# Gate rows taken through memory instead of by diagonal products, Ada units out of the v stage, and the last weight unit in order of tiles

## The chip, the core and the metric

One core of one Trainium2 chip runs the whole program. The metric is the time of one execution on the device, in microseconds (us). A core has five engines that work side by side and wait for one another by semaphores: PE (TensorE, matmuls; PEld is its weight load), DVE (VectorE), ACT (ScalarE), POOL (GpSimd, used here to issue DMAs) and SP (SyncE, which issues most DMAs).

## What is computed

`x` has 256 rows and D = 2048 columns. Two blocks of two layers follow each other; only what lies near the change is written out (a `silu(c)` product, "Ada", gives shift, scale and gate vectors of 2048):

```python
shift, scale, gate = split(silu(c) @ ada_w[i] + ada_b[i], 3)      # i = 0, 1; kv_shift, kv_scale likewise
h = rms_norm(x, norm_g[0]) * (1 + scale) + shift
u, v, z = split(h @ a_w_in, 3)                                    # 3 x 4096 columns
v = layer_norm(gelu(v)); mixed = spatial(v)                       # 16 groups, causal 128 x 128
x = x + gate * ((gelu(u) * mixed * silu(z)) @ a_w_out)            # layer 0: gate0
kv = ...                                                          # shared keys and values
x = x + gate * ((attention(...) * silu(z)) @ b_w_out)             # layer 1: gate1; the output
```

The vectors `gate0` and `gate1` lie along the columns of `x`, so each is needed as a row that is the same in all 128 partitions.

## The kernel before

**Units.** Every weight matrix is cut into units of 128 x 2048 fp32 (1 MB: four chunks of 128 rows by 512 columns). SP loads a unit into one of two buffers `raw` (L311), ACT copies it as fp32r into `w_hi` (`split_hi`, L797), DVE writes the rest `raw - w_hi` into `w_lo` (`split_lo`, L1278), both in two halves, and PE multiplies (L411): for each chunk and each of the two row tiles of `x` the three products hi*hi, hi*lo, lo*hi, so 24 matmuls of 512 columns a unit. Four units make a block of 512 output columns in one pair of PSUM banks; `product` in the PE program does this, and its `half_used` tells ACT that a half of a unit is done, so that `split_hi` of the unit two further on may write there. SP loads the next unit into a buffer once DVE has done both halves of it (`lo_done`).

**Ada.** The vectors shift, scale and gate need 256 Ada units of 128 x 1024 fp32 (512 KB), on DVE alone: `add_ada` (L1289) multiplies a unit by `silu(c)` and adds along the row; eight units give 4 columns of `mod` (128 x 1 each), taken by `take_ada` (L1314). SP issues one Ada load (L318) behind each weight load, from the first stage to the end of the stage in_uz (two more units, of zeros, only fill up the loop). In DVE's order the `add_ada` stands ahead of the `split_lo` of the same step.

**Stages near the change**, in order of time: out_b, two norms, in_v (the v stage, 32 units), in_uz (u and z, 64 units; DVE also normalizes v and PE mixes it), out_g (32 units, eight blocks: 4 from `xb`, 4 from `xa`), a norm (`residual_rms` on ACT, `residual_rows` on DVE), dkv, in_q and attention, then out_q (16 units, four blocks), the last stage. In out_q the blocks 0 and 1 take three units each beside the attention of the last heads, and their fourth units come after it.

**Gate rows.** After each of the first four out_g blocks and at each of the four out_q blocks, DVE's `make_diag` (L1405) writes a 128 x 512 tile with four diagonals of gate columns, PE's `spread` (L445) multiplies it by ones, which leaves 512 gate values in every partition of a bank, and ACT's `copy_row` (L1086) copies them into the tile `rows`. DVE's `add_gated` multiplies the block by `rows` (L1415) and adds it to `res` (L1420). After the last out_q block SP stores 256 x 512 values of the output (L349), as it did for each block before.

What sets the order is each engine's program, written out by hand; the loops run the same steps with register offsets.

Of the kernel before, what the change touches and what calls it, by code (L numbers as in the profile page):

```python
# [39 lines left out]
SMALLS = [("in_b", 80), ("in_uz", 16), ("out_g", 4), ("uq", 48), ("out_q", 4)]  # L40
# [89 lines left out]
ADA_UNITS = ADA_BLOCKS * 8 + 2  # L130
ADA0 = {"in_a": 0, "out_a": 4, "kv": 6, "in_b": 10, "out_b": 18, "in_v": 20, "in_uz": 24}
# [58 lines left out]
def build(nc, x, units, ada_units, vectors, tables, masks, pools, rope_2, spatial, norm_row, c_row, ln_rows, g_kr, g_qr, out):  # L190
    with ExitStack() as ctx:
# [53 lines left out]
        diag = [side_flat[:, i * NB:(i + 1) * NB] for i in range(2)]  # L245
# [42 lines left out]
        diag_ready, ws_ready = sem("diag_ready"), sem("ws_ready")  # L288
# [6 lines left out]
        held = nc.dram_tensor("held", [S, D], F32, kind="Internal").ap().rearrange("(t p) n -> p t n", p=P)  # L295
        block = ctx.enter_context(nc.Block())
# [3 lines left out]
        def _(sp):  # L300
# [33 lines left out]
            n0, pairs = n0 + 4, (ADA_UNITS - m0) // 2  # L334
            with Loop(sp, pairs) as j:
# [11 lines left out]
            for j in range(4):  # L347
# [3 lines left out]
            sp.wait_ge(stored, 4 * 16)  # L351
# [18 lines left out]


        @block.tensor
        def _(pe):
# [5 lines left out]
            def product(name, b, X, units_of=4, cols=NB, bs=0, us=0, j=0, first_group=None, chunk0=0, ahead=None,  # L379
                        qs=None, n0=None, then=None, b0=None, split=None):  # L380
# [9 lines left out]
                for n, q in enumerate(qs, n0):  # L390
                    slot = n % 2

# [48 lines left out]

            def spread(k0, d, ks=0, j=0):

                bank = use(k0, ks, j)
                pe.matmul(bank[:], ones, diag[d], start=True, stop=True).then_inc(small_done, 1)  # L445
# [189 lines left out]

            in_uz(0, None)
# [5 lines left out]
            for half, X in enumerate((xb, xa)):  # L642
                g0 = TURN0["yg"] + 8 * half
                for b in range(4):
                    product("out_g", 4 * half + b, X, first_group=None if b else g0)
                    if half == 0:
                        pe.wait_ge(diag_ready, b + 1)
                        spread(SMALL0["out_g"] + b, b % 2)
                    if half == 0:
# [126 lines left out]
            for b in range(4):  # L776
                if b >= 2:
                    product("out_q", b, xb, b0=OUT_BLOCKS[b])
                pe.wait_ge(diag_ready, 4 + b + 1)
                spread(SMALL0["out_q"] + b, b % 2)  # L780
                if b < 2:
                    product("out_q", b, xb, b0=OUT_BLOCKS[b], qs=(3,), n0=6 + b)


        @block.scalar
        def _(act):
# [263 lines left out]
            def in_v(j, first):  # L1050
# [10 lines left out]
                .then_inc(rms_ready, 1)  # L1061
            def in_uz(j, before):
# [20 lines left out]
            def copy_row(k0, b, ks=0, j=0):  # L1083

                act.wait_ge(small_done, k0 + 1 + ks * j)
                act.activation(at_(rows, b * NB + ks * NB * j, NB), small_bank[k0 % 2][:], ACT.Copy)\  # L1086
                    .then_inc(small_free[k0 % 2], 1)

            act.wait_ge(row_read, 9)

            for half in range(2):
                for b in range(4):
                    only_split("out_g", 4 * half + b)
                    if half == 0:
                        copy_row(SMALL0["out_g"] + b, b)
                    if half == 0:
# [13 lines left out]
            junk = [squares[:, t, :] for t in range(NT)]  # L1110
            par, ps = after("dkv", 0, skip=2)
# [143 lines left out]
            for b in range(4):  # L1255
                if b == 0:
                    act.wait_ge(res_ready, 8)
                    copy_row(SMALL0["out_q"], 0)
# [4 lines left out]
                if b:  # L1263
                    copy_row(SMALL0["out_q"] + b, b)
# [3 lines left out]
        def _(dve):  # L1268
# [25 lines left out]
            def splits(name, b, us=0, j=0, units_of=4, ada=None, ms=8, then=None, skip=0):  # L1294
                n0 = UNIT0[name] + b * units_of
                for q in range(skip, units_of):
                    if ada is not None:
# [104 lines left out]
            def make_diag(i, col):  # L1402

                for c in range(4):
                    ins = dve.tensor_scalar(diag[i][:, c * P:(c + 1) * P], ident, col(c), None, ALU.mult)  # L1405
                ins.then_inc(diag_ready, 1)

            def add_gated(b0, k, blocks, at, ks=0, j=0):

                if k is not None:  # L1410
                    dve.wait_ge(small_free[k % 2], small_read(k) + ks // 2 * j)
                if blocks:
                    dve.wait_ge(res_ready, blocks + 2 * j)
                for t in range(NT):
                    dve.tensor_tensor(rbuf[:, t, :], banks[2 * (b0 % 2) + t][:], at_(rows, at, NB), ALU.mult)\  # L1415
                        .then_inc(bank_free[b0 % 2], 1)
                dve.wait_ge(bank_free[b0 % 2], read_out(b0) + ks * j)
                for t in range(NT):
                    cols = at_(res[:, t, :], at, NB)
                    last = dve.tensor_tensor(cols, cols, rbuf[:, t, :], ALU.add)  # L1420
                last.then_inc(res_ready, 1)

            def add_out(half, b):

                n = 4 * half + b
                if half == 0:
                    make_diag(b % 2, lambda c: mod[:, MOD0["gate0"] + 4 * b + c:MOD0["gate0"] + 4 * b + c + 1])
                after("out_g", n)
                add_gated(BLOCK0["out_g"] + n, None if half else SMALL0["out_g"] + b, n, b * NB)
# [263 lines left out]
            def in_v(j, first):  # L1693
                for b in range(2):
                    par, ps = after("in_v", b, us=8, j=j, ada=8 * ADA0["in_v"] + 4 * b, skip=2 * first * (b == 0),
                                    then={1: lambda: take_ada(ADA0["in_v"], j=j)} if b else None)
# [222 lines left out]
            for q in range(6):  # L1919
                if q == 5:  # L1920
                    for b in range(2):
                        make_diag(b, lambda c: mod[:, MOD0["gate1"] + 4 * b + c:MOD0["gate1"] + 4 * b + c + 1])
# [3 lines left out]
            for b in range(4):  # L1926
                if b >= 2:
                    make_diag(b % 2, lambda c: mod[:, MOD0["gate1"] + 4 * b + c:MOD0["gate1"] + 4 * b + c + 1])
                    splits("out_q", b)
                dve.wait_ge(half_used, 2 * (UNIT0["out_q"] + (7, 8, 12, 16)[b]))  # L1930
                add_gated(OUT_BLOCKS[b], SMALL0["out_q"] + b, 8 + b, b * NB)
# [112 lines left out]
```

## Time and profile before

| | us |
|---|---|
| median of 3 runs (2246.3 to 2249.25) | 2247.27 |
| the profiled execution | 2244.03 |
| its span, first to last instruction | 2242.1 |
| PE busy | 2122.2 (95%) |
| DVE busy | 1570.3 (70%) |
| ACT busy | 1075.4 (48%) |

PE is the engine that is nearly always at work. Matmuls overlap in the records (one of 512 columns lasts 0.39 us and the next starts 0.23 us after it), so what a piece of PE's work costs is read from start to start. The mean granted TensorE clock was 0.977 of the full 2.4 GHz.

### The profile page before, as it was taken

How to read it: one execution, taken by the hardware profiler on the slowest of the kernel's cores; microseconds unless marked ns; L12 is line 12 of the kernel's file. 1: busy time of each engine (PE TensorE's matmuls, PEld its weight loads, DVE VectorE, ACT ScalarE, POOL GpSimd, SP SyncE). 2: the span in 40 equal slices, each digit the busy share in tenths (PEclk: the TensorE clock that was granted, in tenths of full speed). 3: DMA queues.
4: the chain of work that ended last, by engine and by line, in shares of the span. 5: the costliest groups of instructions: out<-in, count | busy, mean ns of one | idle time of the engine just before them, and what ended most of it. 6: DMA issues, size and time to landing. Idle time of an engine off the chain costs nothing. (4 is left out here: it accounts for less than half of the span.)

```text
span 2242.1 us, 29714 instructions
## 1 busy us (share of the span) xinstructions
PE 2122.2 (95%) x9730; PEld 1753.7 (78%) x9730; DVE 1570.3 (70%) x2498; ACT 1075.4 (48%) x1627; POOL 11.3 (1%) x24
## 2 busy tenths in 40 slices
PE   6999988998999999979699999999999979999988
PEld 5888777887888878767588888888888868778876
DVE  5766767776788887966667778787765565556654
ACT  5444444433454544433544444454444355777742
POOL 0000000000000000000000000000000000000000
PEclk9999999999999999989799999999999989999999
DMA  7776676777766666646378877777855536533433
GB/s 276 293 274 248 226 292 223 285 289 257 281 253 226 249 232 249 225 167 247 143 272 307 297 284 280 291 294 286 293 208 182 188 132 225 184 135 132 150 132 132
DMA packets 92447, 523.29 MB, mean 233 GB/s; under 512 B 10288, under 2 KB 10416, under 8 KB 46288
## 3 DMA queue, kind: packets, MB, share of 16 engines
q1 hardware_dynamic: 89936, 510.64, 61.9%
q0 software_dynamic: 1888, 7.41, 1.0%
q10 hardware_dynamic: 544, 4.19, 0.5%
q8 instruction: 50, 0.82, 0.2%
q14 instruction: 29, 0.24, 0.0%
HBM read 518.00 MB, written 4.19 MB: 233 GB/s over the span
## 5 line engine op out<-in xcount | busy, mean ns | idle before, releaser
L797 ACT ACTIVATE w_hi<-raw 128x1024 fp32r<-128x1024 f32 (+1 forms) x704 | 723.9, 1046 | 957.4 <-PE bank L411 604.1
L1278 DVE TENSOR_TENSOR w_lo<-raw,w_hi 128x1024 fp32r<-128x1024 f32 (+1 forms) x704 | 831.3, 1206 | 237.5 <-ACT w_hi L797 237.0
L411 PE MATMUL bank<-w_hi,xa_hi 128*128 128x512 f32 x1952 | 772.9, 396 | 9.8 <-ACT wide L831 6.0
L411 PE MATMUL bank<-w_lo,xa_hi 128*128 128x512 f32 x1952 | 763.3, 391 | 0.0
L411 PE MATMUL bank<-w_hi,xa_lo 128*128 128x512 f32 x1952 | 763.2, 391 | 0.0
L411 PEld LDWEIGHTS bank<-w_hi,xa_hi 128*128 128x128 f32 x1952 | 369.2, 189 | 89.1 <-DVE w_lo L1278 6.5
L411 PEld LDWEIGHTS bank<-w_hi,xa_lo 128*128 128x128 f32 x1952 | 368.4, 189 | 77.9
L411 PEld LDWEIGHTS bank<-w_lo,xa_hi 128*128 128x128 f32 x1952 | 369.0, 189 | 74.8
L411 PE MATMUL bank<-w_hi,xb_hi 128*128 128x512 f32 (+2 forms) x864 | 337.8, 391 | 6.5 <-DVE rbuf L1415 3.6
L411 PE MATMUL bank<-w_lo,xb_hi 128*128 128x512 f32 (+2 forms) x864 | 330.7, 383 | 0.0
L411 PE MATMUL bank<-w_hi,xb_lo 128*128 128x512 f32 (+2 forms) x864 | 330.6, 383 | 0.0
L1289 DVE CUSTOM_DVE_ANT_0 ada_raw<-ada_raw,silu_row,ada_acc 128x1024 f32<-128x1024 f32 x129 | 165.5, 1283 | 109.7 <-DMA ada_raw<-ada_units 109.0
L1289 DVE CUSTOM_DVE_ANT_0 ada_raw<-ada_raw,silu_row 128x1024 f32<-128x1024 f32 x129 | 157.5, 1221 | 95.1 <-DMA ada_raw<-ada_units 92.3
L411 PEld LDWEIGHTS bank<-w_hi,xb_hi 128*128 128x128 f32 x864 | 165.5, 192 | 37.6 <-DVE rbuf L1415 4.0
L411 PEld LDWEIGHTS bank<-w_lo,xb_hi 128*128 128x128 f32 x864 | 165.6, 192 | 29.0 <-issue 0.7
L411 PEld LDWEIGHTS bank<-w_hi,xb_lo 128*128 128x128 f32 x864 | 165.1, 191 | 29.7
L429 PE MATMUL bank<-tab,side 128*128 128x128 f32 x192 | 34.7, 328 | 66.2 <-DVE side L1367 49.5
L429 PEld LDWEIGHTS bank<-tab,side 128*128 128x128 f32 x192 | 26.8, 168 | 73.3 <-DVE side L1367 39.1
L877 ACT ACTIVATE small<-bank 128x384 f32<-128x384 f32 x32 | 15.7, 490 | 104.8 <-PE bank L451 104.8
L429 PE MATMUL bank<-tab,rbuf 128*128 128x128 f32 (+1 forms) x248 | 34.4, 279 | 8.8 <-DVE rbuf L1803 5.0
L539 PE MATMUL bank<-wide,side 128*128 (+2 forms) x192 | 39.0, 348 | 3.4 <-DVE small L1527 2.9
L429 PEld LDWEIGHTS bank<-tab,rbuf 128*128 128x128 f32 (+1 forms) x248 | 28.7, 139 | 15.4 <-DVE rbuf L1803 5.4
(190 smaller groups left out, 1192.2 us busy)
## 6 DMA issues: line engine op xcount, KB each, us to landing
raw<-units SPq DMA_DIRECT2D x352, 1024.0 KB, 4.8
ada_raw<-ada_units SPq DMA_DIRECT2D x258, 512.0 KB, 5.6
rows<-ln_rows POOLq DMA_DIRECT2D x8, 512.0 KB, 5.0
res<-x SPq DMA_DIRECT2D x2, 1024.0 KB, 6.4
held<-res ACTq DMA_DIRECT2D x1, 2048.0 KB, 7.4
res<-held ACTq DMA_DIRECT2D x1, 2048.0 KB, 7.7
out<-res SPq DMA_DIRECT2D x4, 512.0 KB, 7.6
silu_row<-c_row POOLq DMA_DIRECT2D x1, 1024.0 KB, 8.7
```

What stands on the lines that cost most here:

```text
L411: last = pe.matmul(ps[t][:, 0:cols], l, r, start=c == 0 and k == 0, stop=c == CPU * units_of - 1 and k == 2)
L429: last = pe.transpose(bank[0:n, at:at + P], src, ident)
L539: last = pe.matmul(bank[:, i * n:(i + 1) * n], q_t[:, 4 * g + h, t * P:(t + 1) * P], at_(keys_flat, (4 * j + h) * S, n), start=True, stop= ...
L797: act.activation(half_of(w_hi, n0, i), half_of(raw, n0, i), ACT.Copy).then_inc(hi_done, 1)
L877: act.activation(probs_t, small_bank[k0 % 2][:, 0:384], ACT.Copy).then_inc(small_free[k0 % 2], 1)
L1278: dve.tensor_tensor(half_of(w_lo, n0, i), half_of(raw, n0, i), half_of(w_hi, n0, i), ALU.subtract)\
L1289: dve.tensor_tensor_reduce(out=ada_raw[m0 % 2][:], in0=ada_raw[m0 % 2][:], in1=silu_row[:, m0 % 2 * 2 * NB:(m0 % 2 + 1) * 2 * NB], scale=1 ...
```

## The change

- The Ada units no longer run in the v stage; they run on in in_uz and then in out_g, where DVE's `add_ada` stands ahead of each `split_lo` and SP loads an Ada unit behind each weight unit. The two units of zeros go. The load of the rope table into `mask`, which SP issues behind the last Ada unit, moves with it.
- `make_diag`, `spread` and `copy_row` go, eight of each. In their place PE transposes the 16 gate columns of `mod` once for gate0, ahead of in_uz, and once for gate1, behind out_g (`turn_gate`); ACT copies the 16 x 128 result into `small` and stores it in HBM (`store_gate`); POOL loads it into `rows`, repeated over 128 partitions (1 MB), once `rows` is free.
- The last unit of all is multiplied tile by tile: twelve matmuls of row tile 0, then twelve of tile 1. DVE's gated sum of the last block runs by tile too, and SP stores two pieces of 128 x 512.

```diff
-SMALLS = [("in_b", 80), ("in_uz", 16), ("out_g", 4), ("uq", 48), ("out_q", 4)]
+SMALLS = [("in_b", 80), ("gate0", 1), ("in_uz", 16), ("gate1", 1), ("uq", 48)]
-ADA_UNITS = ADA_BLOCKS * 8 + 2
-ADA0 = {"in_a": 0, "out_a": 4, "kv": 6, "in_b": 10, "out_b": 18, "in_v": 20, "in_uz": 24}
+ADA_UNITS = ADA_BLOCKS * 8
+ADA0 = {"in_a": 0, "out_a": 4, "kv": 6, "in_b": 10, "out_b": 18, "in_uz": 20, "out_g": 28}
...
+            n0, m0 = load_both(n0, m0, (UNIT0["in_v"] + 2 - n0) // 2)
+            with Loop(sp, (UNIT0["in_uz"] - UNIT0["in_v"]) // 2) as j:
                 for i in range(2):
                     load_unit(n0 + i, 2, j)
-                    load_ada(m0 + i, 2, j)
-            n0 += 2 * pairs
+            n0, m0 = load_both(UNIT0["in_uz"] + 2, m0, (ADA_UNITS - m0) // 2)
...
+            for t in range(NT):
+                sp.wait_ge(res_ready, 8 + 3 + t + 1)
+                sp.dma_start(out[t * P:(t + 1) * P, 3 * NB:], res[:, t, 3 * NB:]).then_inc(stored, 16)
...
+            for i, (free, count) in enumerate(((row_read, 9), (res_ready, 8))):
+                pool.wait_ge(gate_out, 16 * (i + 1))
+                pool.wait_ge(free, count)
+                pool.dma_start(rows[:], gate_mem[i:i + 1, :].to_broadcast([P, D])).then_inc(row_in, 16)
...
+                    if last_by_tile and q == units_of - 1:
+
+                        pe.wait_ge(lo_done, 2 * n + 2 + 2 * us * j)
+                        for t in range(NT):
+                            for cc in range(CPU):
...
+                            last.then_inc(half_used, 1)
+                        continue
...
+            def turn_gate(name, blocks):
+
+                pe.wait_ge(mod_ready, blocks)
+                pe.transpose(use(SMALL0[name])[0:KC, 0:P], mod[:, MOD0[name]:MOD0[name] + KC], ident)\
+                    .then_inc(small_done, 1)
+
+            turn_gate("gate0", ADA0["in_b"] + 2)
             in_uz(0, None)
...
+            turn_gate("gate1", ADA_BLOCKS)
             pe.wait_ge(rows_begun, 4)
...
+            def store_gate(i):
+
+                k = SMALL0[f"gate{i}"]
+                act.wait_ge(small_done, k + 1)
+                if i:
+                    act.wait_ge(gate_out, 16)
+                act.activation(small[0:KC, 640:768], small_bank[k % 2][0:KC, 0:P], ACT.Copy).then_inc(small_free[k % 2], 1)
+                act.wait_ge(small_free[k % 2], small_read(k))
+                act.dma_start(gate_mem[i].rearrange("(c p) -> c p", p=P), small[0:KC, 640:768]).then_inc(gate_out, 16)
...
+            store_gate(1)
             residual_rms(res_ready, 7, res_ready, 8)
...
+                for tiles in ((0, 1),) if whole is None else ((0,), (1,)):
+                    if whole is not None:
+                        dve.wait_ge(half_used, whole + tiles[0])
```

The places where rows of the engines' programs move follow, of before and of the change. `L` numbers are those of each kernel's own file; a name in square brackets is the semaphore that an instruction waits for.

ACT at the end of out_g, before: the halves of the first dkv units, then `residual_rms` (L850 to L858).

```order
L797 ACTIVATE w_hi<-raw 128x576 [waits half_used,raw_in1]
L797 ACTIVATE w_hi<-raw 128x576 [waits half_used]
L850 ACTIVATE side,stat<-res 128x1536 [waits res_ready]
L850 ACTIVATE side,stat<-res 128x1536 [waits act_steps]
L853 ACTIVATE stat<-stat,tab 128x2 [waits act_steps]
```

The same place of the change.

```order
L824 ACTIVATE w_hi<-raw 128x576 [waits half_used,raw_in1]
L824 ACTIVATE w_hi<-raw 128x576 [waits half_used]
L1096 ACTIVATE small<-bank 16x128 [waits gate_out,small_done]
L1098 DMA gate_mem<-small 16x128 [waits small_free1]
L877 ACTIVATE side,stat<-res 128x1536 [waits res_ready]
L877 ACTIVATE side,stat<-res 128x1536 [waits act_steps]
```

`store_gate(1)` stands between the last split and the squares of the norm, and waits for a transposition that PE does behind the last product of out_g.

DVE in out_g, before, from the end of the first block into the second (L1338 is the low half of two transposed groups).

```order
L1420 TENSOR_TENSOR res<-res,rbuf 128x512
L1338 TENSOR_TENSOR xa_lo<-bank,xa_hi 128x256 [waits hi_turned]
L1338 TENSOR_TENSOR xa_lo<-bank,xa_hi 128x256
L1338 TENSOR_TENSOR xa_lo<-bank,xa_hi 128x256 [waits hi_turned]
L1338 TENSOR_TENSOR xa_lo<-bank,xa_hi 128x256
L1405 TENSOR_SCALAR side<-tab,mod 128x128 x4
L1278 TENSOR_TENSOR w_lo<-raw,w_hi 128x1024 [waits hi_done] x8
```

The same place of the change.

```order
L1443 TENSOR_TENSOR res<-res,rbuf 128x512
L1365 TENSOR_TENSOR xa_lo<-bank,xa_hi 128x256 [waits hi_turned]
L1365 TENSOR_TENSOR xa_lo<-bank,xa_hi 128x256
L1365 TENSOR_TENSOR xa_lo<-bank,xa_hi 128x256 [waits hi_turned]
L1365 TENSOR_TENSOR xa_lo<-bank,xa_hi 128x256
L1316 ISA ada_raw,ada_acc<-ada_raw,silu_row 128x1024 [waits mod_ready,ada_in0]
L1316 ISA ada_acc 128x1
L1305 TENSOR_TENSOR w_lo<-raw,w_hi 128x1024 [waits hi_done] x2
L1316 ISA ada_raw,ada_acc<-ada_raw,silu_row,ada_acc 128x1024 [waits ada_steps,ada_in1]
L1316 ISA ada_acc 128x1
L1305 TENSOR_TENSOR w_lo<-raw,w_hi 128x1024 [waits hi_done] x2
```

The diagonals go, and an Ada unit, with a wait for its load, comes ahead of the two halves of each weight unit.

DVE at the end of the program, before.

```order
L1405 TENSOR_SCALAR side<-tab,mod 128x128 x4
L1278 TENSOR_TENSOR w_lo<-raw,w_hi 128x1024 [waits hi_done] x4
L1415 TENSOR_TENSOR rbuf<-bank,rows 128x512 [waits res_ready,small_free1,half_used]
L1415 TENSOR_TENSOR rbuf<-bank,rows 128x512
L1420 TENSOR_TENSOR res<-res,rbuf 128x512 [waits bank_free1]
L1420 TENSOR_TENSOR res<-res,rbuf 128x512
```

The same place of the change.

```order
L1305 TENSOR_TENSOR w_lo<-raw,w_hi 128x1024 [waits hi_done] x4
L1438 TENSOR_TENSOR rbuf<-bank,rows 128x512 [waits half_used,res_ready,row_in]
L1443 TENSOR_TENSOR res<-res,rbuf 128x512 [waits bank_free1]
L1438 TENSOR_TENSOR rbuf<-bank,rows 128x512 [waits half_used]
L1443 TENSOR_TENSOR res<-res,rbuf 128x512 [waits bank_free1]
```

Tile 0 is multiplied and added while PE may still be at tile 1, and the wait for ACT's copy (`small_free1`) is one for POOL's load (`row_in`).

## Rows read from the trace of the kernel before

**Rows 1.** Busy by stage: window, length, PE, PEld, DVE, ACT, POOL, PEclk, DMA share, GB/s

```profile
1096.00:1273.00 177.00, 176.19 (x783) 145.24 (x783) 126.14 (x155) 78.26 (x88) 0.00 (x0) 1.00 0.74 269
1273.00:1640.00 367.00, 364.88 (x1624) 301.75 (x1623) 284.28 (x391) 174.79 (x193) 9.63 (x18) 1.00 0.79 289
1640.00:1823.00 183.00, 183.00 (x818) 150.49 (x816) 106.34 (x133) 75.45 (x87) 0.00 (x0) 1.00 0.53 188
```

**Rows 2.** Waits of PE in the v stage, then in u/z (total us, times, longest)

```profile
PE bank L411 <- DVE w_lo L1278: 0.8, 1, 0.8
...
PE bank L411 <- DVE w_lo L1278: 2.1, 3, 1.1
```

**Rows 3.** The chain that ended last, in out_q (start us, us, what)

```profile
2168.44 2.33 issue
...
2171.86 5.45 PE bank L411 x24
2177.32 0.86 PE bank L445 x2
...
2185.93 1.29 DVE rbuf L1415 x2
...
2187.27 24.80 PE bank L411 x96
...
2234.73 0.87 PE bank L445 x2
2235.62 0.61 ACT rows L1086
```

**Rows 4.** The end in order of time (start us, us, engine, line, out<-in, xcount, idle before)

```profile
2236.31 1.29 DVE L1415 TENSOR_TENSOR rbuf<-bank,rows 128x512 f32<-128x512 f32 x2 [10.11 <-ACT rows L1086]
2237.63 1.29 DVE L1420 TENSOR_TENSOR res<-res,rbuf 128x512 f32<-128x512 f32 x2
2238.95 0.37 SPq L349 DMA_DIRECT2D out<-res  x1
```

**Rows 5.** PE in order of time, behind the first block of out_g

```profile
1663.73 1.02 PE L445 MATMUL bank<-side,tab 128*128 128x512 f32 x2
1664.59 1.03 PE L429 MATMUL bank<-tab,wide 128*128 128x128 f32 x8
```

**Rows 6.** DVE in order of time, same place

```profile
1670.02 0.86 DVE L1405 TENSOR_SCALAR side<-tab,mod 128x128 f32<-128x128 f32 x4
1670.80 1.22 DVE L1278 TENSOR_TENSOR w_lo<-raw,w_hi 128x1024 fp32r<-128x1024 f32 x1
```

**Rows 7.** Groups of the page: an Ada unit on DVE

```profile
L1289 DVE CUSTOM_DVE_ANT_0 ada_raw<-ada_raw,silu_row,ada_acc 128x1024 f32<-128x1024 f32 x129 | 165.5, 1283 | 109.7 <-DMA ada_raw<-ada_units 109.0
```

**Rows 8.** Waits of DVE in the u/z stage

```profile
DVE ada_raw L1289 <- DMA ada_raw<-ada_units: 70.4, 40, 4.4
```

**Rows 9.** The boundary behind out_g in order of time: ACT, then PE

```profile
1823.32 0.68 ACT L797 ACTIVATE w_hi<-raw 128x576 fp32r<-128x576 f32 x1 [1.97 <-PE bank L411]
...
1827.11 0.29 ACT L853 ACTIVATE stat<-stat,tab 128x2 f32<-128x2 f32 x1
...
1831.97 1.97 PE L429 MATMUL bank<-tab,side 128*128 128x128 f32 x8 [8.69 <-DVE side L1367]
```

**Rows 10.** One line, L943: a DMA issued by ACT (duration ns, starts)

```profile
L943 ACTq DMA_DIRECT2D held<-res x1: 391/391/391, 337.6 to 337.6; - x1
```

**Rows 11.** One line, L1733: the last read of the layer-norm rows

```profile
L1733 DVE TENSOR_TENSOR wide<-wide,rows x16: 683/689/693, 1301.4 to 1624.4; 128x512 f32 x12, 128x512 f32<-128x512 f32 x4
```

**Rows 12.** DMA issues: KB each, median us to landing

```profile
rows<-norm_row POOLq DMA_DIRECT2D x1, 1024.0 KB, 8.0
```

**Rows 13.** One line, L349, the stores of the output: us from issue to landing

```profile
DMA to landing us min/median/max: 2.7/7.6/8.0
```

**Rows 14.** DVE in order of time: the last half of the last unit

```profile
2224.98 1.23 DVE L1278 TENSOR_TENSOR w_lo<-raw,w_hi 128x1024 fp32r<-128x1024 f32 x1 [1.44 <-ACT w_hi L797]
```

**Rows 15.** Busy time by window, within out_q (columns as in rows 1)

```profile
2188.00:2192.00 4.00, 4.00 (x11) 3.13 (x10) 3.83 (x9) 0.00 (x0) 0.00 (x0) 0.50 0.55 227
```

More of the change, by code:

```diff
@@ L345, in _ @@
             assert (UNITS - n0) % 2 == 0
-            for j in range(4):
+            for j in range(3):
                 sp.wait_ge(res_ready, 8 + j + 1)
@@ L379, in product @@
             def product(name, b, X, units_of=4, cols=NB, bs=0, us=0, j=0, first_group=None, chunk0=0, ahead=None,
-                        qs=None, n0=None, then=None, b0=None, split=None):
+                        qs=None, n0=None, then=None, b0=None, split=None, last_by_tile=False):
                 b0 = BLOCK0[name] + b if b0 is None else b0
@@ L391, in product @@
                     slot = n % 2
+                    if last_by_tile and q == units_of - 1:
+                        pe.wait_ge(lo_done, 2 * n + 2 + 2 * us * j)
+                        for t in range(NT):
+                            for cc in range(CPU):
+                                at = cc // 2 * HALF + cc % 2 * cols
+                                hi, lo = (w[slot][:, at:at + cols] for w in (w_hi, w_lo))
+                                xh, xl = (X[i][:, chunk0 + CPU * q + cc, t * P:(t + 1) * P] for i in range(2))
+                                for k, (l, r) in enumerate(((xh, hi), (xh, lo), (xl, hi))):
+                                    last = pe.matmul(ps[t][:, 0:cols], l, r, start=False, stop=cc == CPU - 1 and k == 2)
+                            last.then_inc(half_used, 1)
+                        continue
                     for cc in range(CPU):
@@ L776, in _ @@
             for b in range(4):
[L777 to L780, printed above, removed]
                 if b < 2:
                     product("out_q", b, xb, b0=OUT_BLOCKS[b], qs=(3,), n0=6 + b)
+                else:
+                    product("out_q", b, xb, b0=OUT_BLOCKS[b], last_by_tile=b == 3)
         @block.scalar
@@ L1081, in _ @@
                 in_uz(j + 5, None)
[L1083 to L1089, printed above, removed]
             for half in range(2):
@@ L1296, in splits @@
                 for q in range(skip, units_of):
-                    if ada is not None:
+                    if ada is not None and ada + 2 + q < ADA_UNITS:
                         add_ada(ada + 2 + q, ms, j)
@@ L1400, in rope, with add_gated @@
                             steps.wait()
[L1402 to L1411, printed above, removed]
-                if blocks:
[L1413 to L1421, printed above, removed]
+            def add_gated(b0, rows_read, blocks, at, whole=None):
+                dve.wait_ge(row_in, 16 * rows_read)
+                if blocks:
+                    dve.wait_ge(res_ready, blocks)
+                for tiles in ((0, 1),) if whole is None else ((0,), (1,)):
+                    if whole is not None:
+                        dve.wait_ge(half_used, whole + tiles[0])
+                    for t in tiles:
+                        dve.tensor_tensor(rbuf[:, t, :], banks[2 * (b0 % 2) + t][:], rows[:, at:at + NB], ALU.mult)\
+                            .then_inc(bank_free[b0 % 2], 1)
+                    dve.wait_ge(bank_free[b0 % 2], read_out(b0) - 1 + tiles[-1])
+                    for t in tiles:
+                        cols = res[:, t, at:at + NB]
+                        last = dve.tensor_tensor(cols, cols, rbuf[:, t, :], ALU.add)
+                    last.then_inc(res_ready, 1)
@@ L1423, in add_out @@
             def add_out(half, b):
                 n = 4 * half + b
[L1426 to L1429, printed above, removed]
+                after("out_g", n, ada=8 * ADA0["out_g"] + 4 * n,
+                      then={1: lambda: take_ada(ADA0["out_g"] + n // 2, 0)} if n % 2 else None)
@@ L1432, in _ @@
+                add_gated(BLOCK0["out_g"] + n, 10, n, b * NB)
             for i, s in enumerate([*bank_free, *bank_free, *turn_free, *small_free]):
@@ L1694, in in_v @@
                 for b in range(2):
-                    par, ps = after("in_v", b, us=8, j=j, ada=8 * ADA0["in_v"] + 4 * b, skip=2 * first * (b == 0),
-                                    then={1: lambda: take_ada(ADA0["in_v"], j=j)} if b else None)
+                    par, ps = after("in_v", b, us=8, j=j, skip=2 * first * (b == 0))
                     dve.wait_ge(bank_free[par], read_out(BLOCK0["in_v"] + b) + 2 * j)
```

42 lines of the change are left out of this document (17 added, 25 removed).

## Prediction, made before the run

> **What bounds the kernel now.** I read the windows by stage first, then the waits of PE, the chain of waits at the end, and engines in order of time around three places. The windows show PE busy for 176 of 177 us in the v stage, 365 of 367 in u/z and 183 of 183 in out_g, with DVE at 71, 77 and 58% [rows 1]. So in all three stages the end is set by PE, and an instruction taken from PE there is worth its start-to-start time as long as weights keep coming. DVE feeds PE and follows it: it made PE wait 0.8 us in the v stage, 2.1 us in three waits in u/z, and never in out_g [rows 2], where the view has no row at all. In out_q the chain runs through PE, with a wait of 2.33 us, a stall before 2187.27 that ends with DVE's gated product, and a tail behind the last product [rows 3, 4]. Between stages PE stands idle, 8.69 us behind out_g, while ACT and DVE compute the norm [rows 9].
>
> The sum is made against the profiled execution, 2244.03 us, of which the span is 2242.1. It lies 3.2 us below the median of 2247.27; I carry the difference over to the median.
>
> **1. Eight diagonal products.** In out_g the product of block 0 starts at 1663.73 and PE's next work at 1664.59: 0.86 us [rows 5]. The chain has 0.86 and 0.87 for two of those in out_q [rows 3]. PE waits for nothing on either side, so 8 x 0.86 = **6.9 us less**. DVE's diagonals (0.86 us for four, rows 6) and ACT's copies lie beside PE's work except at the tail (5). The wait of 2.33 us and the stall before 2187.27 stay: the stall is PE's end of the fourth unit of block 1, then ACT's and DVE's halves of a later unit, then L1415, 1.29 us, and the row copy is not in that chain.
>
> **2. Transposing the gate columns.** The first stands in PE's order ahead of u/z. Eight transpositions take 1.03 us [rows 5], so one is 0.13; I take 0.2 (between 0.1 and 0.4) as **0.2 us more**. ACT's copy and DMA issue for it lie where ACT idles, since its next split may only begin when PE frees the half; without that cover they would cost as much as in step 4. The second transposition falls into PE's idle 8.69 us.
>
> **3. Ada units out of v, into out_g.** The v stage loses its one wait: **0.8 us less**. In out_g DVE gets 32 x 1.28 us [rows 7] = 41 us and loses 3.4: 106.3 + 37.6 = 144 us of 180, 80%, above the 77% of u/z. DMA rises from 188 by 32 x 0.52 MB in 180 us = 93 to 281 GB/s, below the 289 that u/z holds [rows 1]. The tight place is behind a block. There the first half of the next split starts at 1670.80, 7.1 us after the block's last product, 0.9 of it the diagonals [rows 5, 6]. With an Ada unit in their place it starts 7.5 us after it and, 1.22 long, ends at 8.7. PE needs it two units later, 2 x 5.45 = 10.9 [rows 3], plus 0.8 for the transpositions (1.03 less their overlap with the next product): a slack of 3.0 us. A wait for an Ada load shorter than that costs nothing. In u/z such waits were 70.4 us in 40, 1.8 on the mean and 4.4 at most [rows 8]. POOL's row load for gate0, 1 MB, starts after 1624.4 [rows 11], lands some 8.0 us later [rows 12], 30 us before it is read, but on the DMA engines it meets weight and Ada loads. The bounds are nothing and, if u/z's 2.1 us for 64 units came back here with 1.5 us from the row load, 3; half of u/z's waits for half its units is **1.0 us more**, which I take. The rope table moves from the start to the end of out_g in SP's order, and its reader stands behind dkv and in_q: nothing. The row load for gate1 starts when out_g's sum is done, and through most of the norm SP has nothing to load, as both buffers are full: nothing, and where it did meet dkv's loads, at most the 1 MB or so that one weight unit takes.
>
> The Trainium skill ("DMA: Bandwidth & Descriptors", section "Issuing engines are not separate DMA queues") says that copies started by any engine run on the same 16 DMA engines and interleave. By it POOL's megabyte is not free beside the loads of SP, and it speaks against this change; the trace agrees in so far as row loads of 512 KB stand beside the u/z waits, though none is tied to one.
>
> **4. The store of gate1 in ACT's order.** At the end of out_g ACT splits from 1823.32 to 1824.0, then squares, and the chain runs through ACT to DVE's rows and PE at 1831.97 [rows 9]. The new copy and DMA issue stand in between. PE's transposition is over before 1824.0, so its wait is hidden. The copy of 16 x 128 lies between 0.29 (128 x 2) and 0.61 (128 x 512) [rows 9, 3]: 0.35. The issue of a DMA by ACT took 0.39 [rows 10], and the wait for the copy's own end about 0.1. **0.8 us more**, between 0.4 (issue overlapped) and 1.5 (if the chain of semaphores is as slow as two instructions more). Behind it the squares are queued, then DVE's reciprocal, and PE.
>
> **5. The tail.** Now: product ends 2235.60, ACT 0.61, DVE 1.29 + 1.29, store issued 2238.95, end 2242.1: 6.5 us [rows 3, 4]. Then: half of 1.29 twice for tile 1 with two gaps of 0.1 = 1.5 us, and the store of half the bytes. The present one landed in 2.7 us [rows 13] and 3.15 pass from its issue to the end. For 256 KB I take 0.3 off (between nothing and 0.7): 2.85. Together 4.35, **2.1 us less**. Tile 0's sum (1.3 us) fits into the 2.7 us in which PE does tile 1. The new wait for both halves of the last unit is met: DVE ended them at 2226.2, and the unit starts 5.45 before 2234.73 [rows 14, 3].
>
> The same page of the Trainium skill (section "Anatomy of one DMA — SWDGE (gpsimd) path") gives about 2.0 us and the bytes by 436 GB/s. By that the 512 KB store would be 3.2 where the row has 2.7, and the half 2.6, which would leave the tail at 2.0 us less or, by its own difference, 2.4.
>
> **Sum:** -6.9 + 0.2 - 0.8 + 1.0 + 0.8 - 2.1 = -7.8. The profiled execution would be 2236.2 us, the median **2239.4 us**, 0.35% faster. About 0.2%, or 4.5 us, is what a measurement of this kernel can tell from no change: "faster" means below 2242.8.
>
> **Rivals.**
>
> *A. One stretch of half clock more or less.* After the stall before 2187.27 the granted clock was 0.50, the lower of its two levels (1.2 and 2.4 GHz), for some us [rows 15]: 96 products took 24.80 us where four units at 5.45 take 21.8, a loss of 3.0 [rows 3]. The wait of 2.33 us at 2168.44 was followed by no loss: the next 24 took 5.45. All idle stretches move by some us. With one such loss more the median is 2242.4, with one less 2236.4. For it: the low clock follows idle time, and every stage boundary has some. Against: the stalls themselves stay as long.
>
> *B. The freed time of out_g is not kept.* PE's four products there gave ACT and DVE 0.86 us each; if DVE with its Ada units is as late as it is freed, 3.4 us come back: 2242.8, no change by the bound. For it: 80% on DVE. Against: a slack of 3.0 us, and only 2.1 us lost in the whole of u/z at a like load.
>
> *C. DVE becomes the bound in out_g (slower).* The place is the first Ada unit behind each of the eight blocks. It waits for its load; a wait of w beyond the moment DVE gets there costs PE w - 3.0. From w = 4.0 at each of the eight the gain is gone (8 x 1.0). With the longest wait of u/z, 4.4, everywhere it is 8 x 1.4 = 11 us more than summed: 2250.6; with 5 us 8 x 2.0 = 16: 2255.4. For it: both loads and DVE are busier than in u/z at this place, where the gated sum and the transposed groups stand ahead. Against: DVE comes late to this place, so that the load has had longer to land than elsewhere, and the mean wait is 1.8.
>
> **Chances.** The forecast, 2237.5 to 2241.5, has 0.61. A has 0.13 for one loss more and 0.11 for one less; B 0.09; C 0.04; 0.02 is left for what I don't see. Range: from 2235.0, below A's gain by the bounds of steps 4 and 5, to 2243.5, above B and A's loss; C is left out. Faster: the forecast, A's gain, two thirds of A's loss and half of B, 0.85. Same: the rest of these, 0.11. Slower: C and part of what I don't see, 0.04.
>
> **What the new profile would show.** No L445, and out_g about 3.4 us shorter from first to last product, with waits of PE for `w_lo` of about 1 us in all. In the v stage no such wait. Behind out_g ACT's 16 x 128 copy and PE idle for 9.5 instead of 8.7 us. After the last product 4.3 us to the end instead of 7.4. The prediction is wrong if PE waits for `w_lo` in out_g for over 4 us, if the store of gate1 costs over 2 us, or if the low clock takes a different number of stretches.

## The result, and the profile after

The change ran in 2232.88 us (median of 8 runs, 2228.07 to 2237.77), the kernel before beside it in 2241.84 (8 runs, 2237.32 to 2249.25): a ratio of 0.9954, 95% interval [0.9938, 0.9969]. That is 9.0 us faster. The sign was forecast, and the gain of 7.8 us that was summed lies inside the interval of 7 to 14 us, but the time itself lies 2.1 us below the low end of the range. The profiled execution took 2229.45 us, its span 2227.8, where 2236.2 was summed.

First the places that the prediction names. Busy time by stage of the changed kernel, for the v stage, u/z and out_g, as in [rows 1]:

```profile
1089.00:1266.00 177.00, 177.00 (x790) 146.53 (x790) 90.96 (x89) 80.49 (x90) 0.00 (x0) 1.00 0.52 184
1266.00:1633.00 367.00, 362.61 (x1611) 300.38 (x1610) 280.83 (x386) 173.32 (x192) 10.16 (x19) 1.00 0.78 287
1633.00:1815.00 182.00, 182.00 (x820) 150.54 (x818) 139.39 (x185) 73.34 (x85) 0.00 (x0) 1.00 0.76 280
```

In out_g DVE is busy 77% (80% was forecast) and the DMAs move 280 GB/s (281). PE is idle for nothing in the v stage or out_g, yet loses 4.4 us in u/z. The waits of PE for `w_lo` in the changed kernel in u/z (compare [rows 2]; the same view of the v stage and out_g has no such row):

```profile
PE bank L440 <- DVE w_lo L1305: 4.4, 2, 2.8
```

The longer one, PE in order of time:

```profile
1346.62 0.80 PE L440 MATMUL bank<-w_hi,xa_hi 128*128 128x512 f32 x1 [2.83 <-DVE w_lo L1305]
1347.21 0.63 PE L440 MATMUL bank<-w_lo,xa_hi 128*128 128x512 f32 x1
1347.64 0.63 PE L440 MATMUL bank<-w_hi,xa_lo 128*128 128x512 f32 x1
```

And DVE, ACT and the load of the weights, same place:

```profile
1329.93 1.23 DVE L1316 CUSTOM_DVE_ANT_0 ada_raw<-ada_raw,silu_row 128x1024 f32<-128x1024 f32 x1 [3.25 <-DMA ada_raw<-ada_units]
1331.08 2.36 DVE L1305 TENSOR_TENSOR w_lo<-raw,w_hi 128x1024 fp32r<-128x1024 f32 x2
1335.33 1.29 DVE L1316 CUSTOM_DVE_ANT_0 ada_raw<-ada_raw,silu_row,ada_acc 128x1024 f32<-128x1024 f32 x1 [1.89 <-DMA ada_raw<-ada_units]
1336.54 2.36 DVE L1305 TENSOR_TENSOR w_lo<-raw,w_hi 128x1024 fp32r<-128x1024 f32 x2
...
1342.88 1.41 DVE L1365 TENSOR_TENSOR xb_lo<-bank,xb_hi 128x256 f32 x4
1344.20 1.22 DVE L1316 CUSTOM_DVE_ANT_0 ada_raw<-ada_raw,silu_row 128x1024 f32<-128x1024 f32 x1
1345.35 0.08 DVE L1316 DVE_READ_ACCUMULATOR2_ANT ada_acc<- 128x1 f32 x1
1345.35 2.35 DVE L1305 TENSOR_TENSOR w_lo<-raw,w_hi 128x1024 fp32r<-128x1024 f32 x2
```

```profile
1339.08 0.33 SPq L311 DMA_DIRECT2D raw<-units  x1
1344.07 2.00 ACT L824 ACTIVATE w_hi<-raw 128x1024 fp32r<-128x1024 f32 x2 [1.96 <-DMA raw<-units]
```

PE stands still from 1343.79. The Ada unit directly ahead of the split (1344.20) is the smaller part of that: ACT had the first half of `w_hi` ready at about 1345.1 only, 0.25 us before DVE's split began, as it had itself waited for the weights. SP had issued their load at 1339.08, just behind DVE's split that frees the buffer (it ends at 1338.9), and they landed 5.0 us later. That split and the one before it had each stood behind a wait for an Ada load, of 1.89 and 3.25 us. So a late Ada load delays a split, the split delays the next weight load into its buffer, and PE pays units later. PE's products then start 0.43 us apart instead of 0.23, and the window there shows the granted clock at 0.50, the lower level (1.2 GHz):

```profile
1347.00:1349.00 2.00, 2.00 (x6) 1.52 (x6) 2.00 (x4) 0.00 (x0) 0.00 (x0) 0.50 0.19 35
```

So here one late split costs twice, in the wait and in the slow products behind it. The Ada waits of DVE in out_g (38.6 us in 21, the longest 3.2) cost PE nothing, as the slack of 3.0 us in step 3 would have it:

```profile
DVE ada_raw L1316 <- DMA ada_raw<-ada_units: 38.6, 21, 3.2
```

The boundary behind out_g, ACT and then PE (compare [rows 9]). The copy took 0.25 us (0.35 taken), the issue 0.33 (0.39), and the squares began 1.24 us after the last split had begun:

```profile
1814.92 0.68 ACT L824 ACTIVATE w_hi<-raw 128x576 fp32r<-128x576 f32 x1 [0.29 <-PE bank L440]
1815.51 0.25 ACT L1096 ACTIVATE small<-bank 16x128 f32<-16x128 f32 x1
1815.79 0.33 ACTq L1098 DMA_DIRECT2D gate_mem<-small  x1
1816.16 1.48 ACT L877 ACTIVATE side<-res 128x1536 f32<-128x1536 f32 x1 [0.40 <-ACT small L1096]
```

```profile
1814.50 0.39 PE L440 MATMUL bank<-w_hi,xa_lo 128*128 128x512 f32 x1
1814.72 0.27 PE L663 MATMUL bank<-tab,mod 128*16 128x128 f32 x1
1824.24 1.97 PE L458 MATMUL bank<-tab,side 128*128 128x128 f32 x8 [9.24 <-DVE side L1394]
```

From out_g's last product to dkv's first: 13.71 us before, 14.37 after, so 0.66 us more (0.8 taken, plus the transposition). From PE's last product of out_g to the norm's first transposition it is 9.74 us (9.08 before).

The tail (compare [rows 4]). The product starts 2223.06 and ends 2223.49; the first store (2222.32) left before it:

```profile
2223.06 0.39 PE L418 MATMUL bank<-w_hi,xb_lo 128*128 128x512 f32 x1
2223.49 0.69 DVE L1438 TENSOR_TENSOR rbuf<-bank,rows 128x512 f32<-128x512 f32 x1 [1.20 <-PE bank L418]
2224.21 0.69 DVE L1443 TENSOR_TENSOR res<-res,rbuf 128x512 f32<-128x512 f32 x1
```

From 2223.49 to the end of the span (2227.8) 4.3 us pass, as was forecast. The page's DMA issues and the line of the last two stores:

```profile
rows<-gate_mem POOLq DMA_DIRECT2D x2, 1024.0 KB, 5.1
```

```profile
DMA to landing us min/median/max: 2.5/2.5/2.5
```

So the named places moved as forecast. The stage lengths tell where the rest of the 14.3 us between the two spans came from. Below they stand for every profiled execution of this study: from the first product of a stage to the first of the next one (out_g holds the boundary behind it, out_q runs to its last product). This is a table worked out from the traces ("to the end" and "end" stop 0.05 us short of the span's end); labels are explained in the experiments.

```
             before  change      e1     e1b      e2      e3      e4      e5      e6      e7      f1      f2      f3      f4
in_a..out_a  326.01  325.73  325.99  326.56  327.70  329.29  324.88  327.49  325.62  325.39  324.75  326.67  324.41  325.59
kv           189.41  185.10  187.24  192.76  188.05  185.79  190.39  188.20  185.38  185.33  185.42  185.28  185.26  185.36
in_b         409.15  408.76  407.23  408.92  410.00  408.88  409.95  408.90  407.23  407.36  407.35  408.03  407.16  407.31
out_b        149.90  148.73  150.05  148.45  148.68  148.64  148.59  148.60  149.88  149.83  149.91  149.49  149.85  149.85
in_v         180.00  178.20  178.63  178.13  179.66  178.13  178.18  178.21  178.61  178.56  178.54  178.39  178.54  178.55
in_uz        368.79  371.99  369.45  370.92  373.03  365.93  367.07  365.63  365.63  365.63  365.52  365.63  365.63  365.52
out_g        194.83  192.16  194.82  197.13  192.06  194.85  193.45  192.10  192.06  191.40  194.83  192.06  192.06  194.83
dkv..z_uq    283.00  283.26  283.21  284.84  283.55  283.29  283.38  285.05  283.47  283.18  283.79  285.18  283.29  283.23
out_q        114.74  110.94  116.50  112.53  114.89  114.84  111.00  112.45  111.05  112.27  116.36  112.58  110.99  116.03
to the end     7.70    4.66    7.69    4.66    4.67    7.69    4.67    6.15    4.67    4.67    7.70    4.67    4.66    7.70
end          2242.0  2227.7  2239.4  2243.1  2240.6  2235.7  2230.3  2231.3  2222.1  2221.9  2232.6  2226.3  2220.4  2233.5
```

Between "before" and "change" 6.2 us of the gain lie in the first four rows (and 0.3 ahead of them), in code that the change does not touch. The changed stages sum to -1.8 + 3.2 - 2.7 - 3.8 - 3.0 = -8.1. What makes executions differ in untouched code, and in u/z by 7 us, had become the question.

### The profile page after: what moved, and what is told of

Its sections match the earlier page's. It is cut to its first block and busy times, and to the rows that moved or that the text cites. A ratio compares the mean times of both kernels' runs of the same rounds, so it can differ in the third digit from the quotient of the medians.

```text
span 2227.8 us, 29620 instructions
## 1 busy us (share of the span) xinstructions
PE 2107.9 (95%) x9716; PEld 1745.5 (78%) x9716; DVE 1560.9 (70%) x2462; ACT 1072.4 (48%) x1621; POOL 12.4 (1%) x26
## 5 line engine op out<-in xcount | busy, mean ns | idle before, releaser
L440 PE MATMUL bank<-w_hi,xb_hi 128*128 128x512 f32 (+2 forms) x856 | 331.2, 387 | 11.3 <-DVE w_lo L1305 3.8
L440 PE MATMUL bank<-w_lo,xb_hi 128*128 128x512 f32 (+2 forms) x856 | 325.9, 381 | 0.0
L440 PE MATMUL bank<-w_hi,xb_lo 128*128 128x512 f32 (+2 forms) x856 | 325.9, 381 | 0.0
```

What stands on the lines that cost most here:

```text
L440: last = pe.matmul(ps[t][:, 0:cols], l, r, start=c == 0 and k == 0, stop=c == CPU * units_of - 1 and k == 2)
```

## The experiments

Each ran in five rounds beside the kernel before: e1 to e3 on one chip (before: 2243.54, 35 runs), e4 to e7 on another (2245.27, 18 runs), f1 to f4 on a third (2245.56, 11 runs).

**e1, e1b: the two kernels again.** No edit; e1 is the kernel before, e1b the changed one.

> The kernel before, unchanged. Theory 1 (the base moves: executions of one and the same program differ by some 12 us, since late weight loads make PE wait and then run at the lower clock): ratio to itself 1.000 within 0.2%, single runs spread over 2237 to 2249 us, and a stage that nothing was changed in (between the first product of in_a and that of in_v) differs from the first trace's 1074.5 us by up to 7 us. Theory 2 (the executions are alike and the change is worth more than its sum of 7.8 us): single runs within 3 us of one another, and stage lengths equal within 1 us.

> The changed kernel, unchanged. Theory 1: ratio 0.9950 to 0.9970 (7 to 11 us less), and against the trace of before the changed places differ by what was summed: out_q from its first to its last product 3.4 us less, last product to end 3.0 less, out_g to the first product of dkv 2.5 to 3.5 less; the rest of the difference lies in stages that were not changed, or in waits of u/z whose places change from run to run. Theory 2: u/z without its 3.2 us loss, and a ratio below 0.9950.

e1: 2243.33 us (12 runs, 2237.32 to 2255.93), ratio 1.0003 [0.9984, 1.0023]. e1b: 2238.96 (12 runs, 2228.04 to 2245.95), 0.9973 [0.9953, 0.9994], just above the 0.9950 to 0.9970 expected. The executions of one program lie up to 18 us apart, more than the 12 expected. e1b's own profile has a span of 2243.2, above that of the kernel before: kv 7.7 us longer than in the first profile of the same program, out_g 5.0 longer. In out_g 1.9 us are waits of PE for `w_lo` (four, 0.9 at most), which step 3 put at 1.0 and the first trace showed as nothing; the boundary behind it took 0.9 us more (15.27 against 14.37). Out_g up to dkv, expected 2.5 to 3.5 us shorter than before, is 2.3 longer.

**e2: the gate rows and the tail alone.** The change with its Ada units left in the v stage:

```diff
-ADA0 = {..., "out_b": 18, "in_uz": 20, "out_g": 28}
+ADA0 = {..., "out_b": 18, "in_v": 20, "in_uz": 24}
...
```

> The change without its Ada part: Ada units stay in the v stage and in u/z (with the two units of zeros), gate rows through memory and the last unit by tile as changed. If the Ada part is worth what its steps gave (0.8 us less in v, 0 to 1 more in out_g): within 1.5 us of the change, ratio to before 0.9955 to 0.9975; out_g as short as in the change. If the Ada units cost PE time in out_g, out_g is shorter here than in the change (over 1 us).

2237.43 us (12 runs), ratio 0.9972 [0.9956, 0.9987], as e1b: leaving out the move of the Ada units costs or gains nothing that shows.

**e3: the Ada units alone.** The kernel before with the inverse edit: its Ada units run in out_g, and the diagonals stay.

> The kernel before with the Ada units moved from the v stage to u/z and out_g and nothing else: diagonals, products and row copies stay. My steps: ratio 0.999 to 1.001. Out_g is where it could lose: DVE has diagonals and Ada units there; slack 2.1 us instead of 3.0, so still no wait of PE for w_lo over 1 us in all. The rival that DVE becomes the bound of out_g: several waits of PE for w_lo there, out_g over 3 us longer than before.

2243.21 us (12 runs), ratio 0.9997 [0.9979, 1.0016]. Its trace has no wait for `w_lo` in u/z at all (365.93 us), against 2.1 in the kernel before: the same code, so the waits there come and go by execution.

**e4: the gate store behind the norm.**

```diff
-            store_gate(1)
             residual_rms(res_ready, 7, res_ready, 8)
+            store_gate(1)
```

> The changed kernel with one step moved: ScalarE issues the second gate store behind the norm of out_g's last block instead of ahead of it. Theory (the store's issue stands in front of the norm at the boundary behind out_g): the PE's idle time there goes from the 9.51 us of the changed kernel's profile back to the 9.07 us of the kernel before, 0.4 us less; everything else as in the change; the ratio to the kernel before stays near 0.996. Rival (the boundary grew for another reason, such as the last tile's addition): the idle time stays at 9.5 us.

2232.32 us (7 runs), ratio 0.9957 [0.9937, 0.9976]. PE's idle time at the boundary:

```profile
1817.55 0.39 PE L440 MATMUL bank<-w_hi,xa_lo 128*128 128x512 f32 x1
1817.78 0.27 PE L663 MATMUL bank<-tab,mod 128*16 128x128 f32 x1
1826.63 1.97 PE L458 MATMUL bank<-tab,side 128*128 128x128 f32 x8 [8.58 <-DVE side L1394]
```

From the last product to the transposition it is again 9.08 us, and to dkv's first 13.71: all 0.66 us were the store's, more than the 0.4 expected. Out_g itself had 0.8 us of waits for `w_lo` here.

**e5: the last unit whole.** SP stores the last block whole again, too.

```diff
...
-                    product("out_q", b, xb, b0=OUT_BLOCKS[b], last_by_tile=b == 3)
+                    product("out_q", b, xb, b0=OUT_BLOCKS[b])
...
-            add_gated(OUT_BLOCKS[3], 11, 8 + 3, 3 * NB, 2 * UNITS - 1)
+                dve.wait_ge(half_used, 2 * (UNIT0["out_q"] + (7, 8, 12, 16)[b]))
+                add_gated(OUT_BLOCKS[b], 11, 8 + b, b * NB)
```

> The changed kernel without its tile-wise last unit: the last gated sum in the old form, four stores of 512 KB, still no diagonal product. Theory (prediction's step 5): the time from the last product to the end, 7.70 us before and 4.67 us with the change, comes to about 6.2 to 6.8 us: of the 3.03 us gained the smaller part belongs to the missing product and its copy, 1.5 to 2.1 us to the tiles and the smaller stores. Rival (the stores' size does nothing, the end is set by the last landing whatever its size): 4.7 to 5.2 us. The whole: 1.5 to 2 us above the change, not separable by the ratio.

2236.32 us (12 runs), ratio 0.9961 [0.9944, 0.9978]. The end in order of time:

```profile
2225.56 1.29 DVE L1435 TENSOR_TENSOR rbuf<-bank,rows 128x512 f32<-128x512 f32 x2 [8.56 <-PE bank L437]
2226.88 1.29 DVE L1440 TENSOR_TENSOR res<-res,rbuf 128x512 f32<-128x512 f32 x2
2228.20 0.37 SPq L358 DMA_DIRECT2D out<-res  x1
```

The last product to the end is 6.15 us, just below the 6.2 to 6.8 expected: 1.55 of the 3.03 belong to the missing product and its copy, 1.48 to the tiles. From the store's issue to the end it is 3.1 us; for the halved one it was 2.8.

**e6, e7: the split ahead of the Ada unit.** The changed kernel with two lines of `splits` exchanged (e7: with e4's edit too).

```diff
                 for q in range(skip, units_of):
+                    split_lo(n0 + 2 + q, us, j)
                     if ada is not None and ada + 2 + q < ADA_UNITS:
                         add_ada(ada + 2 + q, ms, j)
-                    split_lo(n0 + 2 + q, us, j)
```

> The changed kernel with the split of a weight put ahead of the Ada unit in VectorE's order wherever both are due at the same place. Theory (PE's waits for w_lo in the u/z stage come from splits queued behind Ada units): the u/z stage, 372.0 us in the change's first profile with 4.4 us of such waits, comes to 366 to 368 us, and so in every execution; ratio near 0.993. Rival (the weights themselves arrive late, and the split waits for its load whatever stands in front of it): the u/z stage stays at 369 to 373 us in some executions, the ratio stays near 0.996.

> The changed kernel with both moves, the gate store behind the norm and the splits ahead of the Ada units. If both theories hold: boundary behind out_g 9.1 us, u/z stage 366 to 368 us, ratio near 0.992. If neither does: as the change, 0.996, within the interval of about 0.002.

e6: 2223.97 us (6 runs, 2223.05 to 2226.03), ratio 0.9917 [0.9897, 0.9936]; e7: 2224.86 (6 runs, 2223.66 to 2226.17), 0.9920 [0.9901, 0.9939]. The u/z stage is 365.63 us in both, with no wait of PE for `w_lo`. This is the first kernel of the study whose executions agree, within 3 us where those of the change lay 10 and 18 apart (the first result and e1b). Six runs span less than twelve by themselves, but the standard deviation is 1.1 us in e6 and 5.3 in e1b. One u/z stage of 365.63 proves nothing by itself (e5's was as short); the median and the narrow spread do. The 0.66 us of e4 are in e7's trace (out_g 191.40) and not in the medians.

**f1 to f4: the same order in all four kernels.** f1 is the kernel before with those lines exchanged, f2 is e6 again, f3 is e2 so, f4 is e3 so.

> The kernel before with one thing changed: in VectorE's order the split of a weight stands ahead of the Ada unit of the same step. Theory (the Ada unit's wait for its load, in front of the split, is what makes executions of one program differ and costs time on the mean): the executions draw together from a spread of some 15 us to 3 or 4, the median falls by 8 to 12 us to about 2233 (ratio near 0.995), and u/z is 365.6 us long. Rival (the quiet times of the reordered change came from the change's own Ada placement): median and spread stay those of the kernel before.

> The change with the split ahead of the Ada unit, as measured once before on another chip (2223.97 us, 2223.05 to 2226.03, ratio 0.9917). Expected again near 0.9917 of the kernel before. Beside the kernel before in the same order it prices the whole change on a base that hardly moves: prediction's sum -7.8 us, or -8.2 with the tail as the traces have it and the boundary at 0.44.

> The change with the Ada units left in the v stage, and the split ahead of the Ada unit. Theory (where the Ada units run costs next to nothing once they don't stand in front of a split): within 1.5 us of the change in that order. Rival (the v stage or out_g keeps a price for its Ada units): 2 us or more off it, above if the v stage is the dearer place, below if out_g is.

> The kernel before with only its Ada units moved from the v stage to out_g, and the split ahead of the Ada unit. Theory: within 1.5 us of the kernel before in that order, so that the whole of the change's gain is that of the gate rows and the tail (6.9 + 2.1 - 0.4 = 8.6 us by the traces' own pieces). Rival: 2 us or more below it, if the v stage is the dearer place for them.

| | median us, 6 runs | lowest to highest | ratio to before |
|---|---|---|---|
| f1, before | 2233.41 | 2230.34 to 2236.15 | 0.9947 [0.9928, 0.9967] |
| f2, change | 2226.18 | 2222.55 to 2228.06 | 0.9912 [0.9892, 0.9931] |
| f3, Ada stays | 2223.73 | 2222.42 to 2226.37 | 0.9908 [0.9889, 0.9927] |
| f4, Ada moved only | 2234.36 | 2232.96 to 2235.84 | 0.9951 [0.9932, 0.9970] |

The exchange alone gives the kernel before 12 us (7 to 16 by the interval), to the 2233 expected, and its runs lie 6 us apart, where 3 to 4 were expected (18 in e1; the standard deviations are 1.9 and 5.3). f4 stays within the 1.5 us expected of it; f3 is 2.5 us below f2 by the medians, outside of them and on its rival's side (a price of the Ada units in out_g), and the means below leave that open. DVE's waits for Ada loads over the whole program, in the changed kernel:

```profile
DVE ada_raw L1316 <- DMA ada_raw<-ada_units: 214.7, 133, 6.1
```

and in f2:

```profile
DVE ada_raw L1316 <- DMA ada_raw<-ada_units: 24.5, 18, 3.2
```

Behind the split the Ada load has had time to land; ahead of it, DVE stood still with a split queued behind. In none of e6, e7 and f1 to f4 does PE wait for `w_lo` in kv, v, u/z or out_g (in in_a or in_b 0.5 us at most).

The waits for `w_lo` are not all that the exchange removes. Ahead of in_b PE waits for ACT, which copies the last results of kv out of PSUM behind a split of its own. The kernel before, then f1:

```profile
PE bank L411 <- ACT wide L831: 6.0, 1, 6.0
```

```profile
PE bank L411 <- ACT wide L831: 2.3, 1, 2.3
```

In the trace of before ACT had stood 5.07 us there until the weights of that split landed. The wait is 2.28 to 6.02 us in the eight traces with the Ada unit in front, and 2.27 in all six with the split in front. Of the 11.8 us between the traces of before and f1 in the rows from in_a to out_g, this place has 3.75 and the waits for `w_lo` 3.2; the rest is not split up here. That the loads themselves are quicker in the new order, a rival, is not what the traces show: in u/z a weight load lands after 5.3 us on the median and 8.7 at most in before, and after 5.1 and 8.8 in f1. Late loads come in both orders; with the split in front PE does not feel them there.

On this steadier base the whole change (f2 less f1) gains 7.7 us by the means, with some 2.5 us of uncertainty (twice the standard error and a little, from 6 runs each), so that its nearness to the 7.8 summed is closer than these runs can tell; the gate rows and the tail alone (f3 less f1) 9.4 +/- 2.3, and beside moved Ada units (f2 less f4) 8.6 +/- 2.0. The move of the Ada units costs 0.9 +/- 2.0 in one pair (f4 less f1) and 1.6 +/- 2.4 in the other: a gain from it of more than some 1 us is ruled out, a price between nothing and 3 us is not.

## Why the prediction was right and where it was wrong

**The failed step is the base.** "I carry the difference over to the median": the sum was set on 2247.27 us, the median of three runs, and nothing in the range stood for that median's own error. The kernel before came to 2241.84 in the comparison and to 2243.54, 2245.27 and 2245.56 in the three later ones; all 72 runs have a median of 2244.2, 3 us below the base. From there the same sum gives 2236.4, and the 20 runs of the change in the first two comparisons have a median of 2236.4. In the comparison itself the sum from its own base, 2241.84, gives 2234.0: so of the 6.5 us between forecast and measurement 5.4 are the base, and 1.1 are the gain (9.0 for 7.8), of which these runs can't tell whether it is more than scatter. The low end of 2235.0 lay only 4.4 us under the forecast, while single executions of one program lie up to 18 us apart. Three runs (2246.3 to 2249.25) did not show this; the profiled execution, 3.2 us below them, was the one hint, and was used as an offset and not as a sign of spread.

**What makes the spread** was in the rows read, as the order of DVE's program: the Ada unit with its wait ahead of the split. Step 3 asked only whether that costs PE time in out_g, where it was new, and took the 2.1 us of waits in u/z [rows 2] for a property of that stage. It is one of an execution: 0 to 4.9 us over these eight traces in that order. Of the four waits in u/z above 2 us, those of 2.03 (e1), 2.75 (e2) and 2.83 us (the change) had products at the low clock behind them, and the longest, 3.07 (e1b), had none. f1 shows that the order is the cause. The path by which a late Ada load reaches PE, through the release of the weight buffer, is read from the one place in u/z above, and no run tests it by itself. Why an Ada load costs PE time in one execution and not in another stays open too.

The terms, one by one:

- Step 1, -6.9: held in out_g. There the stage went from 194.83 to 192.06 with the boundary's +0.66 in it, so 3.43 us for four products, the 3.44 of 4 x 0.86. In out_q the step is larger, 3.5 to 5.4 us for three products between f1, f4 and f2, f3. The surplus is for the most part rival A's matter: behind the stall there [rows 3] four units took 24.80 us, 3.0 too many; the chain of the changed kernel has

```profile
2176.70 1.29 DVE rbuf L1438 x2
2178.04 39.98 PE bank L440 x168
```

  which for seven units at 5.45 (38.15) is 1.8 too many. The traces' granted clock shows why. Over out_q it is at 0.50 for some 6.8 us in before, 3.4 in the change and f3, 6.8 in f2, and 10.2 in f1 and f4. Traces of one kernel that differ by 3.4 us of it differ by 1.6 in the stage (before and f1). Taken off at that rate, the three products of f1 and f4 less f2 and f3 leave 1.8 to 2.2 us (an estimate), where 2.6 were summed. The prediction named a different number of such stretches as a sign of being wrong, and it came in the first pair: one of 6.8 us became one of 3.4. Its reading that the wait of 2.33 us is followed by no loss held for that execution only: at the same place, behind the same 2.33 us, f2 has the low clock for 3.4 us and f3 (2.32) the full clock.
- Step 2, +0.2: half of it. The u/z stage, right behind the transposition, takes 365.52 us in f1 and f4 and 365.63 in f2 and f3, 0.11 us more. The second transposition lies in PE's idle time, as forecast.
- Step 3, -0.8 and +1.0: the v stage's 1.8 us in the first pair of traces is more than the move gives. In the old order three traces with Ada units in v have 178.6 to 180.0 us there and five without have 178.1 to 178.2, and with the split in front f1 and f2 differ by 0.15. Out_g's waits were 0 in the first trace, in e3 and in e5, 1.9 in e1b, 0.8 in e4: of the size of the 1.0 taken, and nothing with the split in front. The row load for gate0 landed 5.3 us after its issue in the first trace and 7.4 in e1b and e5, where 8.0 was taken. A wait of PE for `w_lo` of 1.56 us ends 1.8 us behind its issue in the first trace, but the load is not shown to be the cause of any. So the page "DMA: Bandwidth & Descriptors" of the Trainium skill (section "Issuing engines are not separate DMA queues"), by which POOL's megabyte shares the engines with SP's loads, stays without a price here.
- Step 4, +0.8: 0.66 with the transposition, and e4 shows that it was the store's place.
- Step 5, -2.1: -2.16 (3.03 less the 0.87 us of the product before the copy, rows 3). The store's part of it, put at 0.3, came out at about that (2.8 against 3.1 us to the end). That page of the Trainium skill (section "Anatomy of one DMA — SWDGE (gpsimd) path") gave an estimate of 2.6 us for the halved store, and 2.5 was measured; of 3.2 for the whole, and 2.7 was. The section is on DMAs that GpSimd issues, and these stores were issued by SP, so it was the nearest figure and not one for this case: the level fits, the share of the bytes is smaller here.
- Rival C (DVE the bound in out_g) did not come: the stage took 192.06 to 192.16 us in the change, e5, e6 and f2, as long as in e2 and f3 without Ada units there. Rival B (its freed time not kept) came in one execution, e1b, whose 197.13 us are above those of the kernel before. Rival A, a stretch of low clock more or less, came in kind: one in out_q was 3.4 us shorter (above), and one came behind the late split in u/z (some 1.5 us), which makes each smaller than the 3.0 us taken. It had been meant for one place; the traces have such stretches in several.

## What to carry to other kernels

A forecast of a time is no better than the base under it: where a change of 0.3% is summed to a tenth of a microsecond, set the range by how far executions of the unchanged kernel lie apart, and distrust a median of three. If executions of one program differ in stages that wait for DMAs, look at what stands in front of the critical work on the feeding engine: work with a wait of its own and no haste (here the Ada unit) belongs behind it. It cost two exchanged lines and gave 12 us (7 to 16), at least about as much as the change studied, and made terms of a few microseconds measurable.

## What the runs showed of the hardware

Identical programs on one chip differed by 18 us in 2240 (e1, 12 runs), and by 3 to 6 (6 runs each) once DVE no longer waited for a load ahead of urgent work. A wait of PE of 2.83 us in a busy stage (the change) was followed by six to seven products at a granted clock of 0.50, some 1.5 us more, and one of 3.07 us at nearly the same place (e1b) by none. A wait of 2.3 us in out_q was followed by the low clock in f2 and by the full clock in f3. A broadcast load of 1 MB from HBM landed in 5.3 us (the change) and in 7.4 (e1b, e5) at one place of the program, where an earlier one had taken 8.0 [rows 12]. The store of 256 KB landed in 2.5 us and that of 512 KB in 2.7.
